# A delta-rule recurrence on 64x64 quarters of TensorE, with its tables stored as blocks of 128 partitions

## The edit

Each group of four block-diagonal products becomes eight products of 64x64 (stationary) in the four quarters of the array: rows by the partitions of the operands, columns by those of the output. Heads are spread so that a quarter holds two of them (`O_ORDER`). `u`, `read` and `write` are one item of the order and no longer two parts. The tables of a chunk lie in DRAM as one block `[128, 1024]` and one `inv` block `[128, 256]`, and are loaded by two transfers into one of six slots; keys and values are stored by two transfers instead of one, the inverses by eight instead of one. The zeroing of the tables' off-diagonal blocks goes. `w` has two PSUM banks, and the projections in the last chunks have one bank instead of two.

```diff
-            dst = d["value"] if kind == "value" else d["keys"][:, :, ("k_beta", "k_rest").index(kind)]
-            sp.dma_start(dst[:, :, n * P:(n + 1) * P], src.rearrange("p (t k) -> p t k", t=TILES))\
-              .then_inc(st_r[no % RING], 16)
+            ...
+            for c in range(2):
+                dst = d["tables"].rearrange("(t c) (h j) x -> c h j t x", c=2, h=2)[c, half, :, :, at:at + P]
+                sp.dma_start(dst, src[c * CHUNK:(c + 1) * CHUNK]).then_inc(st_r[no % RING], 16)
...
-                sp.dma_start(d["solved"], r[:]).then_inc(st_s, 16)
+                for h in range(HEADS):
+                    dst = d["inv"].rearrange("n (r j) (b i) -> r b n j i", r=2, b=PAIRS)[h // PAIRS, h % PAIRS]
+                    sp.dma_start(dst, r[h * CHUNKS:(h + 1) * CHUNKS]).then_inc(st_s, 16)
...
-T_SLOTS = 4
+T_SLOTS = 6
...
+    quarters = [(e, r, c) for e in range(2) for r in range(2) for c in range(2)]
...
-            for r, half in enumerate(halves):
-                sp.dma_start(inv[half, s, :, half], d["solved"].rearrange("(b r n) j i -> n r j b i", b=PAIRS, r=2)[n, r])\
-                  .then_inc(ld_t[s], 16)
-                src = d["keys"][halves[c], t].rearrange("j w (b r k) -> r j (w b) k", b=PAIRS, r=2)[r]
-                sp.dma_start(keys[:].rearrange("p s w b k -> p s (w b) k")[half, s, :, half], src).then_inc(ld_t[s], 16)
-                src = d["value"][halves[c], t].rearrange("j (b r v) -> r j b v", b=PAIRS, r=2)[r]
-                sp.dma_start(value[half, s], src).then_inc(ld_t[s], 16)
+            sp.dma_start(table[:, s], d["tables"][n]).then_inc(ld_t[s], 16)
+            sp.dma_start(inv[:, s].rearrange("p b i -> p (b i)"), d["inv"][n]).then_inc(ld_t[s], 16)
...
                 for b in range(PAIRS):
-                    mm = pe.matmul(ps_m[:, b * P:(b + 1) * P], k_beta[:, s, b], inv[:, s, b], start=True, stop=True)
+                    for r, half in enumerate(halves):
+                        mm = pe.matmul(ps_w[r][half, b * CHUNK:(b + 1) * CHUNK], k_beta[half, s, b], inv[half, s, b], start=True, stop=True)
...
-                for b in (2 * part, 2 * part + 1):
-                    pe.matmul(ps_v[part][:, side_of(b)], inv[:, s, b], value[:, s, b], start=b % 2 == 0, stop=False,
-                              skip_group_check=True)
+                for e, r, c in quarters:
+                    pe.matmul(ps_v[r][halves[c], e * DV:(e + 1) * DV], inv[halves[r], s, 2 * c + e], value[halves[r], s, 2 * c + e],
+                              start=e == 0, stop=False, skip_group_check=True)
...
-                for b in (2 * part, 2 * part + 1):
-                    mm = pe.matmul(ps_v[part][:, side_of(b)], w_neg[:, n % 2, b], state[:, b], start=False, stop=True,
-                                   skip_group_check=True)
-                mm.then_inc(v_full, 1)
+                for e, r, c in quarters:
+                    mm = pe.matmul(ps_v[r][halves[c], e * DV:(e + 1) * DV], w_neg[halves[r], n % 2, 2 * c + e],
+                                   state[halves[r], 2 * c + e], start=False, stop=True, skip_group_check=True)
+                    if e and c:
+                        mm.then_inc(v_full, 1)
...
-                for b in (2 * part, 2 * part + 1):
-                    mm = pe.matmul(ps_kv[part][:, side_of(b)], k_rest[:, n % T_SLOTS, b], v_new[:, b], start=True, stop=True)
+                for e, r, c in quarters:
+                    mm = pe.matmul(ps_kv[c][halves[r], e * DV:(e + 1) * DV], k_rest[halves[c], n % T_SLOTS, 2 * r + e],
+                                   v_new[halves[c], 2 * r + e], start=True, stop=True)
                 mm.then_inc(kv_done, 1)
```

More of the change, by code:

```diff
@@ L41 @@
 PAIRS = HEADS // 2
+O_ORDER = [PAIRS * r + b for b in range(PAIRS) for r in range(2)]
 TILES = S // P
@@ L424 @@
 DK, DV = 64, 128
+T_BETA, T_REST, T_VALUE, TABLES = 0, 4 * DK, 8 * DK, 8 * DK + 4 * DV
 CHUNKS = S // CHUNK
@@ L586, in stored @@
     def stored(slot, before):
-        return sum(32 if kind in ("system", "intra") else 16 for (kind, _), no in ring_no.items() if no < before and no % RING == slot)
+        return sum(32 for no in ring_no.values() if no < before and no % RING == slot)
     def convolutions(m):
@@ L616, in ship @@
                 return
-            dst = d["value"] if kind == "value" else d["keys"][:, :, ("k_beta", "k_rest").index(kind)]
-            sp.dma_start(dst[:, :, n * P:(n + 1) * P], src.rearrange("p (t k) -> p t k", t=TILES))\
-              .then_inc(st_r[no % RING], 16)
+            src = src.rearrange("p (t k) -> p t k", t=TILES)
+            if kind == "value":
+                half, at = n // PAIRS, T_VALUE + n % PAIRS * DV
+            elif kind == "k_beta":
+                half, at = n // 2, T_BETA + n % 2 * 2 * DK
+            else:
+                half, at = n % 2, T_REST + n // 2 * 2 * DK
+            for c in range(2):
+                dst = d["tables"].rearrange("(t c) (h j) x -> c h j t x", c=2, h=2)[c, half, :, :, at:at + P]
+                sp.dma_start(dst, src[c * CHUNK:(c + 1) * CHUNK]).then_inc(st_r[no % RING], 16)
         def store_unit(m):
@@ L733, in decay_part @@
                 act.activation(rest_tok[:], ps_sum[:, 0], ACT.Exp).then_inc(a_step, 1)
-                for par in range(2):
-                    half = slice(par * DK, (par + 1) * DK)
-                    src = ps_sum[half, 1:3].rearrange("p c (t h) -> p c t h", h=HEADS)[:, :, :, par::2]
+                for r in range(2):
+                    half = slice(r * DK, (r + 1) * DK)
+                    src = ps_sum[half, 1:3].rearrange("p c (t h) -> p c t h", h=HEADS)[:, :, :, PAIRS * r:PAIRS * (r + 1)]
                     act.activation(g.chunk_decay[half], src, ACT.Exp).then_inc(a_step, 1)
@@ L1023, in _ @@
                         for par in range(2):
-                            one, to = C_ONES64 + par * CHUNK, i * PAIRS + b
-                            mm = pe.matmul(ps_c[par * DK:(par + 1) * DK, to:to + 1], q_sq[:, b, place:place + CHUNK],
+                            r, col = divmod(2 * b + par, PAIRS)
+                            one, to = C_ONES64 + par * CHUNK, i * PAIRS + col
+                            mm = pe.matmul(ps_c[r * DK:(r + 1) * DK, to:to + 1], q_sq[:, b, place:place + CHUNK],
                                            g.const[:, one:one + 1], start=True, stop=True)
@@ L1128, in recur_order @@
     own(1)
-    for part in range(2):
-        side("u", 0, part)
+    side("u", 0)
     for n in range(CHUNKS):
         wanted = n >= WANTED
-        for part in range(2):
-            side("read", n, part)
+        side("read", n)
         if wanted:
@@ L1142, in recur_order @@
         if n + 1 < CHUNKS:
[L1143 to L1146, removed]
+            side("write", n)
+            side("u", n + 1)
         if wanted:
@@ L1177, in recur @@
     ORDER = recur_order()
[L1180 to L1184, removed]
+    inv = ph.sb("inv", [P, T_SLOTS, PAIRS, CHUNK])
+    table = ph.sb("table", [P, T_SLOTS, TABLES])
+    k_beta = table[:, :, T_BETA:T_REST].rearrange("p s (b k) -> p s b k", b=PAIRS)
+    k_rest = table[:, :, T_REST:T_VALUE].rearrange("p s (b k) -> p s b k", b=PAIRS)
+    value = table[:, :, T_VALUE:TABLES].rearrange("p s (b v) -> p s b v", b=PAIRS)
+    q_pad, intra = ph.sb("q_pad", [P, N_WANTED, HEADS, CHUNK]), ph.sb("intra", [P, N_WANTED, HEADS, CHUNK])
+    w_neg = ph.sb("w_neg", [P, 2, PAIRS, CHUNK])
     state, v_new = ph.sb("state", [P, PAIRS, DV]), ph.sb("v_new", [P, PAIRS, DV])
@@ L1187, in recur @@
     ss, std, rstd = (ph.sb(n, [P, N_WANTED, PAIRS]) for n in ("ss", "std", "rstd"))
-    ps_v, ps_kv, ps_own = ([ph.ps(f"{n}{i}", [P, HALF]) for i in range(2)] for n in ("v", "kv", "own"))
-    ps_m, ps_o = ph.ps("m", [P, HALF]), ph.ps("o", [P, HALF])
+    ps_v, ps_kv, ps_w, ps_own = ([ph.ps(f"{n}{i}", [P, HALF]) for i in range(2)] for n in ("v", "kv", "w", "own"))
+    ps_m, ps_o = ps_w[0], ps_own[1]
     ld_t, ld_w = ph.sems("ld_t", T_SLOTS), ph.sem("ld_w")
-    zeroed, odd_zeroed, own_mm, own_done = (ph.sem(n) for n in ("zeroed", "odd_zeroed", "own_mm", "own_done"))
+    zeroed, state_zeroed, own_mm, own_done = (ph.sem(n) for n in ("zeroed", "state_zeroed", "own_mm", "own_done"))
     m_filled, m_free = ph.sem("m_filled"), ph.sem("m_free")
@@ L1198, in recur, with own_bank, own_bank_free @@
     halves = [slice(r * CHUNK, (r + 1) * CHUNK) for r in range(2)]
+    quarters = [(e, r, c) for e in range(2) for r in range(2) for c in range(2)]
     m_no = {key: n for n, key in enumerate([s for s in ORDER if s[0] in ("w", "out")])}
[L1202 to L1209, removed]
+    own_before = {}
+    for at, (kind, *index) in enumerate(ORDER):
+        if kind == "query":
+            own_before[index[0]] = sum(s[0] == "own" and s[2] == 1 for s in ORDER[:at])
+    FIRST_SINGLE = own_before[WANTED]
+    def own_bank(i):
+        return ps_own[i % 2 if i < FIRST_SINGLE else 0]
+    def own_bank_free(i):
+        return i - 1 if i < FIRST_SINGLE else i
     @block.sync
```

(73 more changed lines are left out.)

27 lines of the change are left out of this document (12 added, 15 removed).

## What the kernel has to compute

```python
T = lax.linalg.triangular_solve(eye + L, eye, left_side=True, lower=True, unit_diagonal=True)
u = jnp.einsum("bhnij,bhnjd->bhnid", T, vc * bc)
w = jnp.einsum("bhnij,bhnjd->bhnid", T, kb * jnp.exp(gcum)[..., None])
...
def step(state, inp):
    v_new = u_i - jnp.einsum("bhck,bhkv->bhcv", w_i, state)
    o = (jnp.einsum("bhck,bhkv->bhcv", q_i * jnp.exp(g_i)[..., None], state)
         + jnp.einsum("bhij,bhjv->bhiv", a_i, v_new))
    k_dec = k_i * jnp.exp(g_last - g_i)[..., None]
    state = state * jnp.exp(g_last)[..., None] + jnp.einsum("bhck,bhcv->bhkv", k_dec, v_new)
    return state, o
```

## Baseline

| what | value |
|---|---|
| median of 3 runs | 861.77 us (851.47 to 864.93) |
| profiled execution: time, span of the slowest core | 852.36 us, 851.1 us |
| TensorE busy over the span | 702.7 us (83%) |
| from 472 to 540 us: TensorE busy | 60.34 of 68.00 us, granted clock 0.95 |
| from 472 to 540 us: DMA | share 1.08, 227 GB/s |
| from 600 us to the end | TensorE busy 227.10 of 251.10 us |
| 430 to 450 us: ScalarE idle for the transfer of a projection (stage) to DRAM | 18.43 us, until 441.98 us |
| first product of `recur` | 453.69 us, after 7.4 us for its weights |

### One profiled run, no edit

One profiled execution on the slowest core, in us unless ns is written; L12 is line 12 of the kernel. 1 busy time (PEld: TensorE's weight loads), 2 busy tenths in 40 slices (PEclk: granted clock), 3 DMA queues, 4 the chain that ended last, 5 costly groups with the idle time before them and its releaser, 6 DMA issues. The chain is left out here.

```text
span 851.1 us, 11358 instructions; the slowest of 8 cores (830.9 to 851.1 us)
## 1 busy us (share of the span) xinstructions
PE 702.7 (83%) x4371; PEld 599.9 (70%) x4375; DVE 472.5 (56%) x687; ACT 245.5 (29%) x434; POOL 225.8 (27%) x217
## 2 busy tenths in 40 slices
PE   0619898888999567999664979969799997999995
PEld 0417688766668456888554979969246996999995
DVE  3799587157536999979932213313466355444301
ACT  5153224363443223331110112116234101333201
POOL 0030224312432995699933000000232100000000
PEclk9999998799999798999887989979859997999998
DMA  8893762026558333642137999998640379988700
GB/s 242 274 323 119 238 208 96 27 80 188 137 148 242 95 99 112 201 133 75 38 136 206 257 222 218 159 206 316 229 167 1 111 245 332 334 296 271 227 1 25
DMA packets 105128, 149.67 MB, mean 176 GB/s; under 512 B 46001, under 2 KB 73073, under 8 KB 104818
## 3 DMA queue, kind: packets, MB, share of 16 engines
q1 hardware_dynamic: 104786, 147.89, 58.8%
q10 hardware_dynamic: 288, 1.05, 0.3%
HBM read 125.78 MB, written 23.13 MB: 175 GB/s over the span
## 5 line engine op out<-in xcount | busy, mean ns | idle before, releaser
L995 PE MATMUL prep_ps_s<-h_hi,h_w_hi 128*128 128x512 f32 x256 | 111.5, 435 | 33.9 <-ACT prep_stage L713 23.8
L995 PE MATMUL prep_ps_s<-h_lo,h_w_hi 128*128 128x512 f32 x256 | 106.6, 416 | 0.0
L995 PE MATMUL prep_ps_s<-h_hi,h_w_lo 128*128 128x512 f32 x256 | 106.2, 415 | 0.0
L995 PEld LDWEIGHTS prep_ps_s<-h_hi,h_w_hi 128*128 128x128 f32 x256 | 51.8, 202 | 51.8 <-ACT prep_stage L713 14.7
L1834 PE MATMUL tail_ps_b<-tail_h,weights_ring 128*128 128x130 f32 x704 | 83.0, 281 | 2.8 <-DVE tail_h L1790 2.8
L1834 PEld LDWEIGHTS tail_ps_b<-tail_h,weights_ring 128*128 128x128 f32 x704 | 81.8, 195 | 4.0 <-issue 3.0
L979 DVE TENSOR_TENSOR prep_gu<-prep_r,h_x_k 128x324 f32<-128x324 f32 (+51 forms) x59 | 64.9, 1099 | 5.8 <-POOL prep_r L816 4.0
L1364 PE MATMUL recur_ps_own<-h_own,weights_ring 128*128 128x130 f32 x448 | 61.2, 290 | 7.5 <-DMA weights_ring<-w_tail_dram 7.4
L1364 PEld LDWEIGHTS recur_ps_own<-h_own,weights_ring 128*128 128x128 f32 x448 | 57.7, 205 | 7.8 <-DMA weights_ring<-w_tail_dram 7.5
L995 PEld LDWEIGHTS prep_ps_s<-h_hi,h_w_lo 128*128 128x128 f32 x256 | 51.4, 201 | 12.8
L995 PEld LDWEIGHTS prep_ps_s<-h_lo,h_w_hi 128*128 128x128 f32 x256 | 51.7, 202 | 11.1
(11 more groups left out here) (248 smaller groups left out, 1224.4 us busy)
## 6 DMA issues: line engine op xcount, KB each, us to landing
weights_ring<-w_tail_dram SPq DMA_DIRECT2D x106, 512.0 KB, 7.7
pa_wa<-w_ada_dram SPq DMA_DIRECT2D x40, 512.0 KB, 15.4
h_raw<-w_in_dram SPq DMA_DIRECT2D x25, 514.0 KB, 5.1
proj_dram<-prep_stage SPq DMA_DIRECT2D x32, 256.0 KB, 2.4
keys_dram<-prep_ring SPq DMA_DIRECT2D x8, 512.0 KB, 4.7
prep_x<-proj_dram SPq DMA_DIRECT2D x8, 512.0 KB, 4.8
value_dram<-prep_ring SPq DMA_DIRECT2D x8, 512.0 KB, 5.6
recur_keys<-keys_dram SPq DMA_DIRECT2D x32, 128.0 KB, 5.7
```

Of the source, the lines that this page charges most:

```text
L995: mm = pe.matmul(ps[half][:], w, h, start=q == 0 and i == 0, stop=q == KD - 1 and i == 2)
```

## Expected

The prediction took TensorE to set the pace of the recurrence. Its terms, -9 (products) +3 (state chain) -13 (table waits) +6 (store of the inverses), summed to -13 us, from 861.8 to 849 us, range 831 to 867.

## On the chip

Faster: a run takes 1.1% less time than it did.

The kernel after the change took 843.39 us (median of 10 runs), the kernel before 856.02 us beside it; the ratio is 0.989 with a 95% interval of 0.9859 to 0.992, about 9.4 us less. In some executions of every kernel the cores of one die show a lower granted clock and take some per cent longer, so every ratio here is taken from executions without it, and where a kernel had too few of those the stretch called the recurrence (defined next) decides, which differs by less than 3 us between the dies of any profiled execution. The profiled execution took 841.95 us; its slowest core spans 840.6 us.

The account below looks back on a forecast made before the run.

Parts of the forecast that it names:

- TensorE sets the pace, the loads cost 18.5 us of waits: Recurrence, about 450 to 597 us: TensorE sets the pace; VectorE waited 40.5 us for it, it waited 18.5 us for tables.
- A step takes 0.75 us instead of 0.90, 9 us gained: Recurrence steps on TensorE: eight 64x64 products take 0.75 us, between 0.45 and 1.09; 63 steps gain about 9 us.
- The state chain, no longer split, loses 3 us: Recurrence: the state chain is no longer split in two parts, put at 3 us lost.
- 13 of the 18.5 us of table waits go: Recurrence loads: same bytes in rows of 4 KB and 1 KB, not 256 and 512 bytes, remove 13 us of TensorE's waits.
- The store of the inverses costs 6 us in the open: Before the recurrence: storing inverses in 256-byte pieces takes 14 us overlapped, delays the last projection store, and loses 6 us openly.
- the case against the forecast: Whole kernel: quarters cost 13 us more, the store 12 us, only 5 us of waits go; about 882 us, slower.

## Review

### Why the prediction was right or wrong

The kernel takes 0.989 of its former time (0.9859 to 0.992), about 9 us less. This is a loss of 12.5 us ahead of the recurrence and a gain of 20.3 us in it ("the recurrence" is the stretch from the first to the last own projection). The main cause of the gain is that the tables now come by transfers over all 128 partitions in rows of 4 KB and 1 KB: with these loads alone, the old products and a contiguous store of the inverses, the recurrence fell from 140.5 to 127.8 us. The quarters gave another 8.6 us, but only on top of the fast loads; with the old loads they left the chunks up to chunk 13 at 102.9 us, against 102.5 us. The cause of the loss is the scattered store of the inverses: with a contiguous one the recurrence began at 449.6 us on average, as before the change. The forecast of a small gain, 849 us for a kernel of 861.8 us, had the direction right and the sum near, and several terms wrong.

- "TensorE sets the pace, the loads cost 18.5 us of waits." Half right. The loads were a limit of equal rank. A chunk without a wait took 5.81 us and needs 640 KB of tables and 1.25 own projections of 512 KB, which makes 226 GB/s, an estimate; 227 GB/s were delivered. With the quarters on the old loads the wait for tables rose from 17.1 to 25.8 us and no time was gained up to chunk 13. The forecast added up the gains of products and loads as if each could be had alone.
- "A step takes 0.75 us instead of 0.90, 9 us gained." Mis-sized. A step takes 0.49 to 0.57 us, and each return to the dense products between the steps costs 0.2 us; with the returns counted in, a step saves 0.27 us and not 0.15 us. A chunk is 1.08 us shorter, 16 us over 15 chunks. The price had been taken between half of the old cost and that of products on row halves, which keep all 128 columns and took 1.09 us for eight. In the time 8.6 us of the 16 arrive. Waits for tables take back 5.2 us of it (2.2 us with the old products, 7.4 us with the quarters); the rest is not accounted for. The Trainium skill, in "TensorEngine Tiling (Array Packing)", section "Key Properties", says that a change of the tiling mode drains the engine; by that rule every own product behind a step starts late, and the trace agrees: 1.09 us for an own half against 0.89 us, and 0.90 us again with the old products.
- "The state chain, no longer split, loses 3 us." Not seen. With the new loads, the old products and the chain not split, two chunks took 11.62 us as before, and TensorE waits for VectorE's state update nowhere in the recurrence. Instead the own projections wait 5.1 us for ScalarE in the last chunks, since they have one PSUM bank there; the forecast did not look at the banks.
- "13 of the 18.5 us of table waits go." With the loads alone 14.9 of 17.1 us went, and 12.7 us of the time with them. In the changed kernel 8.8 us went. The reason given, longer pieces, was half of it: pieces of 256 bytes over all partitions brought the recurrence back to 141.4 us, but the same long rows in transfers of 32 and 64 partitions brought it to 138.6 us, and halving only the table's transfer cost 16.8 us, where six transfers that each cover all 128 partitions cost 7.3 us. The Trainium skill, in "DMA: Bandwidth & Descriptors", section "Rules for kernel authors", asks for transfers of 128 partitions, and calls two transfers to disjoint halves not worth while because they share the same engines. The trace agrees with the advice and goes beyond it: the halves were not equal but slower, 262 GB/s against 322 GB/s over the same 25 us in the middle of the recurrence.
- "The store of the inverses costs 6 us in the open." This is the step that failed by most: it cost 12.5 us. The path was named rightly (the last projection store queued behind it, ScalarE and the phase's end waiting), and 14 us for the store itself was near: the queue took 13.66 us to issue its eight transfers of 1,024 pieces, with the DMA engines at a share of 0.66. What failed is the step from there to 6 us, which is what remains of 14 us without the 7.8 us that the old store took to land. The old store held its queue for 0.32 us, and the projection store behind it was issued at once and landed beside it; ScalarE went on 8.6 us after the old store's issue and 19.5 us after the new one's. With a contiguous store in the changed kernel it was 8.8 us, the recurrence began at 449.6 us again, and the kernel's lowest run was 829.8 us, against 841.3 us for the changed kernel's.

That the sum came near is partly luck. The store and the saving of TensorE were each taken at about half of their size, on opposite sides; and the 9 us forecast for the quarters match the 8.6 us that arrived only because about half of what TensorE saved was lost again. In the case against the forecast, 882 us left out the 3 us of the state chain that the forecast's own sum has; it did not come about, as quarters cost far less than row halves.

### What to carry to other kernels

Before halving an engine's work, compare what its stage asks of the DMA engines with what they deliver. Here a chunk asked for about 226 GB/s (1.31 MB in 5.81 us, an estimate) where 227 were delivered, and faster products on the old loads gained nothing in the first 13 chunks; the loss of 2% came in the last three, with what else had changed there. A layout in DRAM that makes every load one transfer over all 128 partitions with long rows was worth 12.7 us here with the same bytes, but the scattering must happen somewhere: put the scattered store where nothing is queued behind it. When judging such a store, count the queue's time to issue its pieces, and look at what is next in that queue.

### What the runs showed of the hardware

Loads into 64 partitions were slower than loads into 128 with the same rows and bytes: over the 25 us that begin 38 us after the first own product, with two transfers of 64 partitions instead of one for the table, the cores ran at 262 GB/s on average, and with one at 322 GB/s, the DMA engines reading as fully busy both times (shares 1.05 and 0.99). Why is not shown.

Eight stores of 1,024 pieces of 256 bytes took 13.66 us to issue, 1.7 us each; one store of the same 2 MB in rows of 16 KB took 0.33 us to issue. Over the 13.5 us of the scattered issue the DMA engines read 0.66 busy at 125 GB/s; while the contiguous store ran, 0.76 busy at 303 GB/s.

A wait cost TensorE more than its length. Windows of the kernel after (busy times, then granted clock, DMA share and GB/s): idle for 4.9 us, then busy, then recovered; and below them the first step behind the wait and the next `read`.

```profile
503.00:507.90 4.90, 0.00 (x0) 0.03 (x1) 0.59 (x2) 0.00 (x0) 0.00 (x0) 0.89 1.04 328
507.90:513.00 5.10, 5.10 (x57) 4.42 (x57) 0.81 (x4) 0.76 (x2) 0.00 (x0) 0.50 0.94 314
514.40:527.00 12.60, 12.60 (x242) 11.27 (x241) 4.84 (x16) 4.36 (x10) 0.00 (x0) 1.00 0.99 315
```

```profile
507.90 1.12 PE L1380 MATMUL recur_ps_w<-recur_inv,recur_table 64*64 64x64 f32 x16 [5.10 <-DMA recur_inv<-inv_dram]
...
514.34 0.67 PE L1399 MATMUL recur_ps_v<-recur_state,recur_w_neg 64*64 64x128 f32 x16
```

After the idle stretch the clock is granted at 0.50, that is 1.2 GHz, for the next 5.1 us: an own half takes 2.04 us there (508.95 to 510.99) instead of 1.09 us. From `w` to the next `read` it took 6.44 us (507.90 to 514.34) where the same steps without a wait took 3.79 us (482.59 to 486.38), so the wait of 5.10 us cost about 2.6 us more than itself.
